# GpSimd splits weight tiles and input blocks with one instruction of 1024 columns for each half instead of four of 256

### What does this kernel compute?

```python
D_MODEL, SEQ, DEPTH, D_FF = 1024, 1024, 2, 2816

def reference(x, c, ada_w, ...):
    c_act = jax.nn.silu(c)
    for l in range(DEPTH):
        mod = c_act @ ada_w[l] + ada_b[l]
        sh1, sc1, g1, sh2, sc2, g2 = jnp.split(mod, 6, axis=-1)
        if l == N_A:
            k_band, v_band = _shared_kv(x, c_act, kv_norm_g, kv_ada_w, kv_ada_b, kv_w)
        h = _modulate(x, norm1_g[l], sh1, sc1)          # rmsnorm(x) * (1 + scale) + shift
        if l < N_A:
            y = _forgetting_attention(h, a_w_in[l], a_b_f[l], a_w_o[l])
        else:
            y = _swa_sinks(h, b_w_q[j], b_sinks[j], b_w_o[j], k_band, v_band)
        x = x + g1[:, None, :] * y
        h = _modulate(x, norm2_g[l], sh2, sc2)
        x = x + g2[:, None, :] * _conv_ffn(h, ffn_w_up[l], ffn_conv_w[l], ffn_conv_b[l], ffn_w_down[l])
    return _rmsnorm(x, final_g)
```

### What does the change do?

The list of four column ranges that the three loops go through becomes one range of all 1024 columns. Operands, waits, semaphores, their counts and the order of tiles stay. Where a half took four instructions of 256 columns on GpSimd it takes one of 1024.

```diff
         @block.gpsimd
         def _(pool):
-            QUARTERS = [slice(q, q + 256) for q in range(0, D, 256)]
+            WHOLE = [slice(0, D)]
 
             def split(t):
...
-                    for q in QUARTERS:
+                    for q in WHOLE:
                         last = pool.tensor_scalar(to[:, 0, q], raw[:, q], 1.0, 1.0, ALU.mult, ALU.mult)
                     last.then_inc(w_hiP, 1)
                     pool.wait_ge(w_hiP, highs_before(t, False) + 1)
-                for q in QUARTERS:
+                for q in WHOLE:
                     last = pool.tensor_tensor(to[:, 1, q], raw[:, q], to[:, 0, q].bitcast(F32), ALU.subtract)
                 last.then_inc(w_loP, 1)
...
-                for q in QUARTERS:
+                for q in WHOLE:
                     last = pool.tensor_tensor(H[:, k, 1, q], hfA[:, k % 2, q], H[:, k, 0, q].bitcast(F32), ALU.subtract)
                 last.then_inc(hA_lo, 1)
```

### Where does the old version spend its time?

The page is one execution under the profiler, slowest core; times in us unless marked ns, Lnnn a source line. Parts: engine busy times, 40 slices in busy tenths (PEclk is TensorE's granted clock), DMA queues, the critical chain, the costliest instruction groups (busy, mean ns, idle before and its releaser), DMA issues.

```text
span 899.1 us, 14897 instructions; the slowest of 8 cores (875.7 to 899.1 us)
## 1 busy us (share of the span) xinstructions
PE 791.3 (88%) x5620; PEld 733.4 (82%) x5620; DVE 565.8 (63%) x1155; ACT 423.6 (47%) x795; POOL 426.0 (47%) x515
## 2 busy tenths in 40 slices
PE   0358988998999899987979999999998988999996
PEld 0135877897889779966979999999998988999996
DVE  3793667887787888768359978884543552443401
ACT  4624355555555556654457655554326523322201
POOL 0897544206422432219948999999982000000000
PEclk9988999999999999998989988888888877888899
DMA  8772244656655655538435787678887915787700
GB/s 264 246 223 71 97 121 163 213 184 204 186 177 185 217 198 151 162 83 269 142 117 181 252 252 232 235 244 278 278 266 224 325 52 184 240 268 246 230 1 24
DMA packets 49743, 172.69 MB, mean 192 GB/s; under 512 B 5906, under 2 KB 8338, under 8 KB 49544
## 3 DMA queue, kind: packets, MB, share of 16 engines
q1 hardware_dynamic: 41600, 145.84, 50.4%
q10 hardware_dynamic: 8072, 25.90, 9.8%
HBM read 171.13 MB, written 0.59 MB: 191 GB/s over the span
## 4 chain that ended last, share of the span: by engine, by line
PE 50%; POOL 21%; DVE 13%; issue 8%; ACT 4%; DMA 4%; SPq 0%; DVEq 0%; ACTq 0%; POOLq 0%
PE banks L561 47%; POOL splB L525 14%; POOL splA L525 3%; POOL H L543 2%; DVE banks L1276 2%; DMA z_raw<-in_w_z 2%; PE banks L644 2%; DVE K L1262 2%; DMA ada_raw<-in_ada_t 1%; DVE ada_raw L1201 1%; DVE PT L1295 1%; DVE Q L1257 1%; ACT Pr L948 1%; POOL splA L521 1%; ACT PB L1152 1%
## 5 line engine op out<-in xcount | busy, mean ns | idle before, releaser
L525 POOL TENSOR_TENSOR splB<-rawB,splB 128x256 fp32r<-128x256 f32 x272 | 245.9, 942 | 15.3 <-ACT splB L867 14.7
L1201 DVE CUSTOM_DVE_ANT_0 ada_raw<-ada_raw,cb,modb 128x1024 f32<-128x1024 f32 x112 | 162.8, 1461 | 12.4 <-DMA ada_raw<-in_ada_t 12.0
L561 PE MATMUL banks<-H,splB 128*128 128x258 f32 x1056 | 139.2, 298 | 7.8 <-DVE H L1405 4.5
L561 PEld LDWEIGHTS banks<-H,splB 128*128 128x128 f32 x1056 | 137.6, 210 | 9.5 <-DVE H L1405 4.9
L561 PE MATMUL banks<-H,splA 128*128 128x512 f32 (+1 forms) x576 | 129.3, 371 | 0.0
L521 POOL TENSOR_SCALAR splA<-rawA 128x256 fp32r<-128x256 f32 x80 | 40.8, 534 | 182.6 <-PE banks L561 182.2
L561 PEld LDWEIGHTS banks<-H,splA 128*128 128x128 f32 x576 | 96.9, 198 | 16.3 <-issue 1.0
L948 ACT ACTIVATE Pr<-banks,nm 86x1024 f32<-86x1024 f32 x48 | 53.4, 1113 | 96.5 <-DVE nm L1278 96.5
L561 PE MATMUL banks<-H2B,rawC 128*128 128x130 f32 x704 | 95.3, 309 | 2.5 <-DVE H2B L1401 1.9
L561 PEld LDWEIGHTS banks<-H2B,rawC 128*128 128x128 f32 x704 | 94.9, 224 | 2.9 <-DVE H2B L1401 2.1
L867 ACT ACTIVATE splB<-rawB 128x1024 fp32r<-128x1024 f32 x71 | 74.2, 1052 | 41.3 <-DVE mods L1201 31.3
(11 more groups left out here) (140 smaller groups left out, 1214.1 us busy)
## 6 DMA issues: line engine op xcount, KB each, us to landing
rawC<-in_w_stream SPq DMA_DIRECT2D x82, 512.0 KB, 5.4
rawB<-in_w_stream SPq DMA_DIRECT2D x78, 512.0 KB, 5.1
ada_raw<-in_ada_t SPq DMA_DIRECT2D x65, 512.0 KB, 4.4
ada_raw<-in_ada_t ACTq DMA_DIRECT2D x31, 512.0 KB, 5.0
rawA<-in_w_stream SPq DMA_DIRECT2D x24, 512.0 KB, 5.0
ada_raw<-in_ada_t SPq DMA_DIRECT2D x8, 1024.0 KB, 10.3
bias<-scratch_f ACTq DMA_DIRECT2D x16, 512.0 KB, 4.8
X<-in_x_t SPq DMA_DIRECT2D x4, 1024.0 KB, 14.9
```

Of the source, the lines that this page charges most:

```text
L525: last = pool.tensor_tensor(to[:, 1, q], raw[:, q], to[:, 0, q].bitcast(F32), ALU.subtract)
L561: last = pe.matmul(dst, stat, mov, start=start, stop=stop)
L1201: V_.tensor_tensor_reduce(raw, raw, cb[:], 1.0, modb[:, b:b + 1], ALU.mult, ALU.add, mods[:, b:b + 1]).then_inc(ada_step, 1)
```

### How long did it take before?

| | before |
|---|---|
| time, median of 3 runs | 884.24 us (883.12 to 894.01) |
| profiled execution, span of its slowest core | 899.1 us (cores 875.7 to 899.1) |
| TensorE busy | 791.3 us, 88% of the span |
| VectorE busy | 565.8 us, 63% |
| GpSimd busy | 426.0 us, 47%, 515 instructions |
| ScalarE busy | 423.6 us, 47% |
| chain that ended last, by engine | PE 50%, POOL 21%, DVE 13%, issue 8%, ACT 4%, DMA 4% |

### What was predicted before the run?

GpSimd was taken to bound the start, TensorE to be full later. Gains of 4.3 and 3 us (start), 3 (attention) and 1 (to 634 us), less 3 for VectorE's waits, made 8 us: 876 us, 8 in 10 between 862 and 889.

### What happened to the run time?

Slower: a run takes 4.3% more time than it did.

| | before | after |
|---|---|---|
| time, median | 884.77 us (883.12 to 894.01, 4 runs) | 922.52 us (921.83 to 952.51, 4 runs) |
| ratio after to before | | 1.0427 (95% interval 1.04 to 1.0454) |
| profiled execution, span of its slowest core | 899.1 us | 920.0 us |
| GpSimd busy | 426.0 us | 303.9 us |
| VectorE busy | 565.8 us | 638.1 us |

What follows compares the result with a forecast made beforehand.

Steps and rivals of the forecast that it cites:

- VectorE's longer waits take 3 back: Whole kernel: the sum's only loss term, 3 us for VectorE waiting longer on GpSimd's longer instructions.
- strongest rival: Softmax chain: VectorE held about 2.8 us instead of 0.7, some 20 waits of 1 us more, start saving fails: 904 us; no own chance.
- The start: 7 us forecast: 25 to 84 us, GpSimd bounds: 4.3 us from fixed cost of 12 halves, 3 us from a fifth of H's waiting.
- the prediction took 120 and called 170 the most: Fixed cost in ns per GpSimd instruction, estimated from copy and memset; three boundaries saved give 0.36 us a half.
- come to bind: Start: VectorE, ScalarE and the transfers then limit, so only a fifth of H's 14.6 us waiting, 3 us, is given back.
- Attention: 3 us forecast: 100 to 420 us: TensorE waits for GpSimd only at a change of tiles, about eight halves, 3 us gained.
- a faster GpSimd has almost nothing to give: 475 to 634 us: GpSimd is full but so is TensorE (156.29 of 159, clock 0.86); gain 1 us.
- GpSimd stopped once and not four times: GpSimd's halves: something, thought to be VectorE with two SBUF inputs, stalls GpSimd between instructions; one instruction can be stopped only once.

### Why was the prediction wrong?

The prediction was 876 us (862 to 889), with 0.07 for slower by over 2%; the change takes 922.5 us beside 884.8, 4.3% slower.

**The main cause.** GpSimd's subtractions of 1024 columns, 2.34 us long instead of 0.71, hold up each VectorE instruction with two SBUF inputs that comes while they run. In the up stage of the first feed-forward (its first projection, 22 pairs of weight tiles) the low half of its output hid went from 0.59 to 1.94 us on average and the modulation row's dot from 1.64 to 2.71, so VectorE freed TensorE's PSUM banks later. TensorE waited 30.0 us for that, and the stage grew from 141.8 to 165.6 us. With the low halves of the output projection and all later tiles put back to 256 columns the kernel took 890.6 us; with those from the feed-forward on at 1024 columns and all else as before it took 918.0 us beside 887.9. That the wait is for the rest of the other engine's instruction, and not a share of bandwidth, was shown by cutting the up stage's dots to 16 of 1024 columns: they still took 1.59 us on average and up to 2.4 us, against 0.23 undisturbed, and 20 of the 22 ended within 0.05 us of the end of GpSimd's work.

That is what the Trainium skill says in "SBUF — State Buffer", section "SBUF: two separate sides": the port pair that VectorE and GpSimd share is "an **exclusive lock**, not a bandwidth split", held for the whole instruction, and a VectorE instruction with two SBUF inputs needs it against a GpSimd one that reads SBUF. The traces agree: the subtraction of hid ended 0.3 us after the GpSimd instruction it met, and the taps, with one input in PSUM, took 0.48 us in both kernels.

**The step that failed: "VectorE's longer waits take 3 back".** The mechanism was known to the prediction and given as its strongest rival, with a hold of about 2.8 us, 20 waits of 1 us more each and 904 us; but the sum had 3 us for it, from no row. The term was mis-sized by ten times: the low halves of the tiles from the feed-forward on, alone at 1024 columns, cost 30 us (918.0 beside 887.9). The place was missed too. The rival put the waits in attention's softmax chain, where a modulation row's dot took 1.35 us on average instead of 1.32; most of the waits came in the feed-forward stage. VectorE's busy time in the whole kernel grew by 72 us (565.8 to 638.1).

An estimate made afterwards, from durations of these traces, gives the size. The up stage has at least three such instructions in each of its 22 pairs of tiles (the dot, the product of cV and cG, the low half of hid). If each waits for half of a GpSimd instruction, that is 22 x 3 x 1.17 = 77 us with 2.34 us, 42 us with two of 1.26 us, and 24 us with four of 0.71 us, which the kernel before paid already. The measured means, less the undisturbed 1.26 + 0.41 + 0.41 us, give 68, 38 and 24 us. So the change adds about 54 us, of which VectorE's 26 idle us in the stage (busy 116 of 142) can hide a part: some 28 us are left, and the stage grew by 23.8. Two of 512 columns add 18 us, which fit, and there the stage did not grow. For the single instruction the half is not right: the product of cV and cG hardly met GpSimd after the change (0.53 us), and the low half of hid nearly always did.

**The start: 7 us forecast, nothing gained.** The fixed cost was there, and larger than taken. Undisturbed subtractions of 256, 512 and 1024 columns take 713, 1257 and 2339 ns, which is 2.12 ns a column and 170 ns fixed; the prediction took 120 and called 170 the most. GpSimd's work from 25 to 84 us fell from 55.0 to 36.8 us on core 5. But the last low half of H ended at 83.2 instead of 80.3 us there. Of these 2.9 us 2.0 were already there when VectorE began its first row's dot, at 24.7 instead of 22.7, and that beginning varies from 22.6 to 24.9 us between cores whichever the kernel. So about 1 us was lost, as the chain turned round. ScalarE's wait for VectorE's normalised block rose from 6.0 to 29.1 us, and GpSimd now waited for ScalarE (21.2 us). Each block needs two dots and a product on VectorE, and a row's dot there took 1.96 us instead of 1.70, the product 1.91 instead of 1.31. The prediction said that VectorE, among others, would "come to bind", and only took a smaller gain for it.

**Attention: 3 us forecast, a loss.** The first matmul of the output projection came 6.8 us later in the mean of the eight cores (433.2 instead of 426.4), the 1 us of the start included; on core 5 it was 12.3. GpSimd was not what attention waited for (before the change it waited itself, 182 us, for TensorE to release slots), and its tiles were finished sooner without a gain. With the low halves of the output projection and all later tiles put back to 256 columns the mean is 429.6, so about half of the loss hangs on the output projection's tiles, whose subtractions run beside attention's end. The runs do not divide it between single waits, and this part of the cause stays open. Two of VectorE's instructions there that have one SBUF tensor and a scalar as inputs took longer as well: the scaling of the softmax rows at the end of attention went from 0.93 to 1.36 us on average, and in the gate's chain behind the start one instruction of 16 x 1024 went from 0.78 to 2.78 us.

**The up stage: "a faster GpSimd has almost nothing to give" was wrong too.** It was read on a core whose granted clock there was 0.86, where TensorE looked full. That core needed 142.3 us for the stage and core 5, at 0.98, 141.8: the clock made no difference, so it was not TensorE that set the pace. On core 5 TensorE had 131.5 us of work in 141.8 and waited 13.7 us in and behind that stage for GpSimd's tiles. With two instructions of 512 columns the stage took 132.2 us and the kernel 871.7, 1.5% faster than before. So fewer instructions do pay, up to a length at which VectorE's waits no longer fit: the best of the three lengths tried is the middle one (256: 885, 512: 872, 1024: 923 us).

**What was right:** GpSimd stopped once and not four times. Against the quickest of its kind a tile's subtraction lost four times 0.23 us before and 0.29 us after, and GpSimd's busy time fell from 426.0 to 303.9 us. The saving did not reach the kernel's time, because TensorE now waited for VectorE.

**Which instruction pays is not fixed.** With the hid subtraction moved to GpSimd the kernel took 902.9 us and the row's dot grew to 3.0 us. With ScalarE's row issue moved so that the hid subtraction no longer met GpSimd (0.42 us), the product of cV and cG met it instead (2.48 us), and the kernel still took 915.9 us, with VectorE busy 151 of the up stage's 161 us. The loss belongs to VectorE's queue as a whole.

### What carries over to other kernels?

Before lengthening GpSimd's instructions, count the VectorE instructions with two SBUF inputs that run beside them: here each could wait for one whole GpSimd instruction, whatever its own width, so the length of GpSimd's instruction was the worst wait of the other engine. Against it stands a fixed cost, here 0.17 us an instruction; try the lengths in between, since the best one here (512 columns, 1.26 us) lay between two worse ones. A term of "longer waits elsewhere" needs the same care as the gain. As an estimate take the number of these instructions times half of the new length, less the same with the old length, and set it against that engine's idle time in the stage; in this kernel's up stage that gave both outcomes, and no other stage was tried. And read whether an engine is the limit on a core with an even clock, or on two cores with different ones.

### What did the runs show of the hardware?

- A VectorE instruction of one column also waits: the coefficient of a block at the start (128x1, inputs mods and gain in SBUF) took 151 ns in the median and 2307 at most after the change (666 and 687 before it, on the slowest core).

```profile
L1224 DVE SCALAR_TENSOR_TENSOR coef<-mods,gain x8: 148/151/2307, 27.1 to 77.0; 128x1 f32<-128x1 f32 x8
```

- GpSimd's copy to float32r takes 393, 612 and 1037 ns for 256, 512 and 1024 columns, 0.83 to 0.86 ns a column and about 175 fixed; the subtraction takes 2.12 ns a column. The Trainium skill has about 2.6 cycles an element for two inputs, on a 1.2 GHz clock ("GPSIMD Engine Reference", section "Performance versus the Vector engine"), which makes 2.17 ns as an estimate; the traces agree.
- Both sides pay: GpSimd's subtraction of 1024 columns took up to 3402 ns, 1.06 us above its shortest, a little under one VectorE dot (1.26 us).
